# Split expert scores: three 192-column products into one PSUM range, gelu straight from PSUM

**Profiler page.** How to read it: one execution, slowest core, us unless ns; L and a number is a source line. 1 busy time by engine, 2 the same in 40 slices (tenths; PEclk the granted TensorE clock), 3 DMA queues, 4 the chain that set the end, 5 groups by cost and what they waited for, 6 DMA issues and landing times.

```text
span 2940.4 us, 40794 instructions
## 1 busy us (share of the span) xinstructions
PE 2735.7 (93%) x16848; PEld 2299.6 (78%) x16848; DVE 1703.9 (58%) x2709; ACT 910.3 (31%) x1250; POOL 255.3 (9%) x155
## 2 busy tenths in 40 slices
PE   6899898988788899899898999999999999999999
PEld 3687686766678499799798998899999776667777
DVE  1356574521332543364527797888776777777666
ACT  1001012412111133233321103455544444444443
POOL 0000000000000000000000112444322011111000
PEclk8999998899787699899999999999999999999999
DMA  9877655466020367755348788999999999999985
GB/s 397 343 259 270 213 229 191 147 206 244 2 92 36 145 256 293 315 193 193 125 163 257 286 335 324 357 390 355 394 419 382 368 403 420 421 389 397 366 334 237
DMA packets 178509, 819.48 MB, mean 279 GB/s; under 512 B 24927, under 2 KB 107423, under 8 KB 126495
## 3 DMA queue, kind: packets, MB, share of 16 engines
q1 hardware_dynamic: 146486, 646.97, 57.1%
q0 software_dynamic: 20928, 151.08, 12.8%
q10 hardware_dynamic: 10920, 18.95, 2.2%
HBM read 777.30 MB, written 48.02 MB: 281 GB/s over the span
## 4 chain that ended last, share of the span: by engine, by line
PE 62%; DVE 15%; DMA 13%; SPq 4%; ACT 3%; issue 2%; ACTq 0%; POOL 0%; DVEq 0%
PE psum L1209 7%; PE psum L602 5%; PE psum L1009 5%; PE psum L1010 5%; PE psum L1011 5%; PE psum L1160 4%; DMA ring<-in_w_peer_v 4%; DVE w_lo L2351 3%; PE psum L1210 3%; DMA ring<-in_w_ada 3%; PE psum L1250 2%; PE psum L1251 2%; PE psum L1235 2%; PE psum L1236 2%; PE psum L1237 2%
## 5 line engine op out<-in xcount | busy, mean ns | idle before, releaser
L2351 DVE TENSOR_TENSOR w_lo<-ring,w_hi 128x1024 fp32r<-128x1024 f32 x424 | 498.4, 1221 | 217.8 <-ACT w_hi L1656 217.7
L1656 ACT ACTIVATE w_hi<-ring 128x1024 fp32r<-128x1024 f32 x424 | 412.9, 1045 | 26.8 <-ACT CK L1643 19.0
L1209 PE MATMUL psum<-h_both,w_hi 128*128 128x384 f32 x1344 | 398.8, 366 | 1.7 <-DVE h_both L2367 0.8
L602 PE MATMUL psum<-hT,ring 128*128 128x264 f32 x1600 | 373.7, 395 | 6.2 <-DVE xT L2078 6.2
L602 PEld LDWEIGHTS psum<-hT,ring 128*128 128x128 f32 x1600 | 308.8, 194 | 67.3 <-issue 7.2
L1210 PE MATMUL psum<-h_both,w_lo 128*128 128x192 f32 x1344 | 337.0, 251 | 0.0
L1209 PEld LDWEIGHTS psum<-h_both,w_hi 128*128 128x128 f32 x1344 | 253.2, 188 | 33.0 <-issue 33.0
L1210 PEld LDWEIGHTS psum<-h_both,w_lo 128*128 128x128 f32 x1344 | 257.4, 192 | 0.0
L1160 PE MATMUL psum<-hT,ring 128*128 128x192 f32 x1408 | 232.4, 329 | 5.7 <-ACT CK L1636 5.0
L1160 PEld LDWEIGHTS psum<-hT,ring 128*128 128x128 f32 x1408 | 231.5, 192 | 6.2 <-issue 5.2
L1235 PE MATMUL psum<-w_hi,acts 128*128 128x512 f32 x512 | 204.7, 400 | 4.7 <-DVE arena L2426 4.0
(11 more groups left out here) (450 smaller groups left out, 4666.4 us busy)
## 6 DMA issues: line engine op xcount, KB each, us to landing
ring<-in_w_peer_u SPq DMA_DIRECT2D x64, 2048.0 KB, 12.1
ring<-in_w_peer_v SPq DMA_DIRECT2D x64, 2048.0 KB, 13.0
ring<-in_w_ada SPq DMA_DIRECT2D x48, 2048.0 KB, 12.2
ring<-in_w_in SPq DMA_DIRECT2D x42, 2048.0 KB, 8.1
arena<-gelu_scratch SPq DMA_DIRECT2D x64, 384.0 KB, 5.0
arena<-route_w SPq DMA_DIRECT2D x64, 384.0 KB, 7.4
ring<-in_cache_cmp SPq DMA_DIRECT2D x64, 256.0 KB, 3.4
ring<-in_cache_slc SPq DMA_DIRECT2D x128, 128.0 KB, 2.2
```

The costliest lines, as they stand in the source:

```text
L602: mm = pe.matmul(bank[b + j][:, 0:NT], w[:, k, j * P:(j + 1) * P], hT[:, k, :], start=(k == 0), stop=(k == KT - 1))
L1209: pe.matmul(out[:, 0:2 * ND], top[:, k, c], h2_both[:, :, k, 0:ND], start=k == 0, stop=False)
L1656: act.activation(w_hi[:, s % 2, cols], ring[:, s, cols], ACT.Copy).then_inc(S["expert_hi"], 1)
L2351: dve.tensor_tensor(w_lo[:, s, cols], ring[:, s, cols], w_hi[:, s % 2, cols], ALU.subtract).then_inc(S["expert_lo"], 1)
```

**Old kernel.**

| What | Value |
|---|---|
| Time, median of 3 (lowest to highest) | 2927.83 us (2922.41 to 2928.32) |
| Profiled execution: time, span | 2942.24 us, 2940.4 us |
| PE busy, whole span | 2735.7 us (93%) |
| VectorE busy, whole span | 1703.9 us (58%) |
| 384-column matmuls (L1209) | 1344, busy 366 ns each |
| 192-column matmuls (L1210) | 1344, busy 251 ns each |
| VectorE's sum of the halves (L2359) | 42, 956 ns each |
| gelu on ScalarE in this stage (L1643) | 42, 526 ns each |

**Reference program.**

```python
def _peer(h, P):                       # h: (tokens, 2048)
    ...
    # eidx: the 16 chosen experts of each token and head, wts: their softmax weights
    act = jax.nn.gelu(jnp.einsum('thkd,td->thk', P['w_peer_u'][eidx], xb))
    return jnp.einsum('thk,thkd->td', wts * act, P['w_peer_v'][eidx])
```

**Patch.** The three products of each slice become three matmuls of 192 columns, all accumulated in one PSUM range of 192 columns. VectorE's sum (`score_sum`) goes, with its semaphore `u_sum`. ScalarE's gelu reads PSUM directly, with the function that the first 22 tiles already use, and TensorE waits for that gelu before it writes the bank pair again.

```diff
             def expert_scores(n):
                 s, part = n % 4, n % 2
-                pe.wait_ge(S["u_sum"], n - N_FP + 1)
-                if n == N_FP:
-                    pe.wait_ge(S["gelu_early"], N_FP + 2)
+                pe.wait_ge(S["gelu_early"], n + 1)
...
-                        pe.matmul(out[:, 0:2 * ND], top[:, k, c], h2_both[:, :, k, 0:ND], start=k == 0, stop=False)
-                        mm = pe.matmul(out[:, ND:2 * ND], rest[:, k, c], h2_hi[:, k, 0:ND], start=False, stop=k == KT - 1)
+                        pe.matmul(out[:, 0:ND], top[:, k, c], h2_hi[:, k, 0:ND], start=k == 0, stop=False)
+                        pe.matmul(out[:, 0:ND], top[:, k, c], h2_lo[:, k, 0:ND], start=False, stop=False)
+                        mm = pe.matmul(out[:, 0:ND], rest[:, k, c], h2_hi[:, k, 0:ND], start=False, stop=k == KT - 1)
...
                     if first and j == 0:
-                        pe.wait_ge(S["u_sum"], N_U - N_FP + 1 + half)
+                        pe.wait_ge(S["gelu_early"], N_U + 1 + half)
...
-            def early_gelu(n):
+            def gelu(n):
                 s = n % 4
                 act.wait_ge(slot_used[s], U_USE + n // 4 + 2)
                 act.wait_ge(S[f"gelu_stored{s % 2}"], 16 * (n // 2 + 1))
                 act.activation(early_x[:, s % 2], psum[:, s % 2 * 2:s % 2 * 2 + 2, 0:ND], ACT.Gelu_apprx_tanh).then_inc(S["gelu_early"], 1)
-                store_gelu(n)
-
-            def gelu(n):
-                s = n % 4
-                act.wait_ge(S["u_sum"], n - N_FP + 3)
-                act.activation(early_x[:, s % 2], early_x[:, s % 2], ACT.Gelu_apprx_tanh).then_inc(S["gelu_early"], 1)
                 store_gelu(n)
...
-            dve.sem_inc(S["u_sum"], 2)
...
-            def score_sum(r):
-                s, b = r % 4, r % 2
-                dve.wait_ge(slot_used[s], U_USE + r // 4 + 2)
-                dve.wait_ge(S[f"gelu_stored{b}"], 16 * (r // 2 + 1))
-                dve.tensor_reduce(early_x[:, b], psum[:, 2 * b:2 * b + 2, 0:2 * ND].rearrange("p j (v t) -> p j t v", v=2),
-                                  AX.X, ALU.add).then_inc(S["u_sum"], 1)
...
                 gathered_work(n)
-                score_sum(n)
```

More of the change, by code:

```diff
@@ L331, in build_program @@
             chosen chosen_turned chosen_evac onehot route_mm route_free route_stored
-            split_hi split_lo gelu_early gelu_stored0 gelu_stored1 expert_hi expert_lo u_sum
+            split_hi split_lo gelu_early gelu_stored0 gelu_stored1 expert_hi expert_lo
             staged_out staged_in u_in0 u_in1 v_in0 v_in1 u_dot u_weight v_mm group_act group_turned
@@ L1686, in _ @@
                     hi(N_FP)
-                early_gelu(n)
+                gelu(n)
                 if n == 0:
```

**After the run.** The kernel now needs 1.7% more time.

The changed kernel takes 2980.64 us (median of 4, 2979.65 to 2992.72) against 2928.07 us (2922.41 to 2929.66) before: ratio 1.0169, 95% interval 1.0139 to 1.0199, so 41 to 58 us slower. (The two medians alone, 52.6 us apart, give 1.018.)

What follows compares the result with a forecast made beforehand. The prediction took TensorE to bound the changed stage, through the pace of its matmul starts. From 2928 us it added 66 for the third weight load and took off 4 given back: 2990 us, range 2970 to 3006.

Steps and rivals of the forecast that it cites:

- That TensorE's pace decides: In the changed stage, TensorE, busy 480.73 of 491.10 us, is the bound, so its pace in matmul starts counts.
- That a third weight load sets the new pace: In each of 1344 slices, three matmuls paced by loads take 0.336 us instead of 0.287: 66 us more.
- That the vanished sum gives little: In the changed stage, earlier free banks and relieved VectorE and DMA may give back 3 to 6 us.
- That the sum lies off the path: In the changed stage, VectorE's sum (42 x 0.956 us) isn't on TensorE's path; TensorE idles only 10 us of 491.
- The rival: In each slice, loads hide behind 192 columns, three matmuls take 0.27 us; about 2900 us in all; chance of faster 0.06.

**Why the prediction was right.**

**That TensorE's pace decides.** The forecast began with the stage in which TensorE was busy 480.73 of 491.10 us and put the whole effect on the pace of its matmuls. The stage grew by 54.3 us and the span by 50.5; outside the stage the time moved by 4 us. Right.

**That a third weight load sets the new pace.** This is the main cause of the measured 52.6 us. The forecast divided the old 287 ns of a slice (a matmul of 384 streamed columns, then one of 192) into two parts: about 0.18 us for the long stream, under which a weight load of 0.11 us is hidden, and about 0.11 us for the load that runs beside the short matmul and sticks out from under its stream. Three matmuls of 192 columns were therefore to take 3 x 0.112 = 0.336 us, for the same 576 columns. The changed kernel shows 0.336 us. The third digit was partly luck: the rows gave 0.11 (0.110 for matmuls of 32 columns), 0.112 was put into the sum without a row of its own, and with 0.110 the sum was 8 us lower. Two runs separate this from its rivals. With 128 instead of 192 streamed columns in two of the three matmuls the slice still took 0.334 us, and the time stayed 59 us above the kernel before: the stream does not set it. With 64 instead of 128 weight columns in those two loads (in 15 of 16 slices), and all 192 streamed columns kept, the slice fell to 0.29 us and the time to 2936.02 us against 2936.15 before: the load does. The one thing that this leaves open is that halving the weight columns also halves the PSUM partitions that are written.

By the Trainium skill ("TensorE: Matmul & The Clock Gate", section "LDWEIGHTS") a load lasts its columns divided by 1.2, in ns; as an estimate from that page 107 ns for 128 columns and 53 for 64. For 128 columns the traces agree: 0.11 us from load to load. For 64 they show only that the load takes no more than the 0.09 us of the 192-column stream.

**That the vanished sum gives little.** The forecast gave back 3 to 6 us for earlier free banks and a relieved VectorE. The give-back was 9.6 us of TensorE's waits, mostly for gathered rows (8.0 us became 0.8). With the split alone and the sum kept, TensorE's idle time fell from 10.4 to 4.1 us, so about 6 us of the give-back come with the slower pace, which leaves the gathers more time in each tile, and about 3 with the missing sum. (At the old pace the missing sum took 5.1 us away; the two sources overlap.) This term had its size low, 4 us in the sum against 9.6, and left out the larger of its two sources. The 5.6 us are over half of the 9 us between 2990 forecast and 2980.64 measured. Another 1.6 us, an estimate from the two traces, are the clock: with the long waits went two stretches at half clock, 9.8 us in all, and one of 6.7 us came. The forecast had no term for it.

**That the sum lies off the path.** Only nearly so. With the old pair of matmuls and the sum taken away (one of the three products left out of the result), the kernel took 2924.23 us against 2936.15, 0.4% less. The two halves of the change thus have opposite signs: about +52 us for the split alone (2987.89), about -12 us for the missing sum alone, of which some 5 us go with a higher granted clock, as an estimate. In the slower stage less of it is left to gain: with the split alone the stage grew by 59.2 us, with the sum gone too by 54.3.

**The rival.** The other way out read the 0.09 us from the 192-column matmul's start to the next matmul's as a load that hides behind 192 columns, gave 0.27 us for three such matmuls and 2900 us in all. The measured slice is 0.336 us. The starts in the matmul row are no safe sign of what is hidden: in the run with 128 streamed columns they came 0.14, 0.08 and 0.11 us apart while the loads started every 0.11 us.

**What to carry to other kernels.**

In this kernel a matmul takes the longer of its own stream and the next matmul's weight load, so cutting a wide matmul in two with the same weights adds a load that nothing hides (here 0.049 us net for each of 1344 slices) even though not a column is added. Before splitting, compare the streamed columns with the load's time: at 128 fp32r weight columns a load is 0.11 us; 192 streamed columns (0.09 us) do not cover it, 264 (0.122 us) do. The other half of such a change should be weighed by itself: here, with the wide matmul left alone, it was worth 0.2 to 0.6%, in a run that left out a product. And where a change makes TensorE's waits vanish, look at the granted clock too, since stretches at half clock can go with them.

**What the runs showed of the hardware.**

- fp32r matmuls with loads of 128 columns and short streams run at 0.11 us each; with loads of 64 columns at 0.09 us or less. The 0.19 us (0.14 at 64 columns) that the load row gives as duration is not the pace.
- From start to start fp32r matmuls take 0.09 us at 192 columns (behind loads of 64), 0.122 us at 264 and 0.229 us at 512 (mostly with loads of 128).
- A second matmul with the same weights is preceded by a load of its own (1344 loads for each of the three lines in the kernel after).
- Three fp32r accumulations in a row into one PSUM range run at 0.336 us a slice, and at 0.335 us when only two of the three go into one range.
- Behind a wait of 3.6 us for gathered rows and one of 4.2 us TensorE ran at half clock, until 5.5 and 4 us after the wait's end; in the kernel after, where a wait of 0.8 us was left at this place, it kept full clock. At half clock three 192-column matmuls took 0.64 us instead of 0.336.
- TensorE's waits for gathered rows shrank from 8.0 to 4.1 us without any change to the gathers or to VectorE, by a longer tile alone.
